# Decay rows of the later layers' mLSTM: three rounded terms and a one-pass product in place of an fp32 product

## The chip, the core and the metric

The kernel runs on one core of one Trainium2 chip. The time is device microseconds (us) of one launch, the median of three runs: 2769.44 us before the change (2768.34 to 2771.04).

The engines are named as in the profile: PE is TensorE's matmuls, PEld its weight loads, DVE is VectorE, ACT is ScalarE, POOL is GpSimd, SP is the engine that issues most DMAs.

## The reference, cut to what matters

The program is a first block (attention, retention, mixture of experts) and then two later layers of an mLSTM with sliding-window attention and a convolutional feed-forward. The change touches the mLSTM of the later layers. The reference writes it with chunks and a running state:

```python
bc = jnp.cumsum(chunks(log_f), axis=-1)
dlog = b_[..., :, None] - b_[..., None, :] + li_[..., None, :]
dlog = jnp.where(causal, dlog, -jnp.inf)
inter = b_ + m[..., None]
m_row = jnp.maximum(inter, jnp.max(dlog, axis=-1))
w_intra = jnp.exp(dlog - m_row[..., None])
s = jnp.einsum('bhtd,bhsd->bhts', q_, k_) * w_intra
h = num / jnp.maximum(jnp.abs(den), jnp.exp(-m_row))[..., None]
```

The kernel takes all 512 tokens at once. With b the running sum of log_f over the whole sequence and a = log_i - b, the weight of key s for query t is exp(a_s - max(0, running maximum of a up to t)) on and below the diagonal. So each of the four heads has one row of 512 numbers, minus that running maximum (the decay row), which must stand on all 128 partitions, and one column a_s per key tile, which goes in as the bias of the exponential.

## The kernel before

All work is written out by hand, engine by engine; nothing is scheduled by a tool. The same lists of steps (`project_steps`, `mlstm_steps`) are walked by PE, DVE and ACT, each with its own part of every step, and semaphores join them. An engine runs its instructions in the order written.

A later layer begins with projections. `project_pe` multiplies the normed tokens by the weight columns, in jobs of eight chunks of three products each (weights and tokens are split into a high and a low rounded part, so a product is three one-pass products, line 392). Between the chunks stand the steps of the sliding-window attention, eight pairs of two pieces: "scores" (PE line 673; DVE adds the mask, takes the maximum and its negative, lines 730 to 736; ACT takes the exponentials, line 762), "turn" (PE transposes the probabilities, line 689; DVE copies them out, line 752), "values" (PE line 708; ACT copies the result out, line 769) and "back" (PE line 718; ACT line 777). PE's turn of a piece waits for ACT's exponentials of that piece, ACT waits for DVE's negated maximum, and DVE has in its queue, between two pairs, whatever else the steps ask of it.

Two such other things concern the change. `gate_logs_dve` follows the last key tile and takes the log-sigmoid of the forget gates; its first instruction (line 2885) zeroes a row. `gate_rows_dve` at the "lf" step, between the masks of one pair and the copies and masks of the next, copies the forget row out of PSUM (line 2895), scans it (2897), subtracts (2898), scans the maximum (2899), forms the floor row (2900) and negates the maximum in place (2901, into `Y.top`, four partitions). The last of these counts up the semaphore `ranked`, for which only the "back" gate step of PE waits (line 2815).

Then comes `mlstm_pe`. Its "decays" steps spread the decay row of head k over 128 partitions: an fp32 product of a 4x128 table (one row of ones in row k) and `Y.top[0:4]` (line 3194). Decays 0 and 1 stand first, decay 2 ahead of the values of head 0, decay 3 behind them. DVE adds the causal mask to the diagonal blocks (line 3225), ACT takes the exponentials (lines 3304 and 3306), DVE multiplies the scores of PE line 3206 by them (line 3240), PE takes the values (line 3218) and DVE normalizes (lines 3252 to 3257). The steps of an output product (PE line 392) fill PE's time between them.

POOL makes the low parts of the weights (line 349), reading SBUF all the while, in pieces of 128x256.

Of the kernel before, what the change touches and what calls it, by code (L numbers as in the profile page):

```python
# [18 lines left out]
F32 = mybir.dt.float32  # L19
# [4 lines left out]
ALU = mybir.AluOpType  # L24
AX = mybir.AxisListType

P = 128
D = 1024
S = 512
# [31 lines left out]
MH = 4  # L61
CONV = 4
FCONV = 3
W_AK = 2056
W_GATES = 1536
W_AQ = 1544
# [15 lines left out]
def tables():  # L82

    p = np.arange(P)[:, None]
    parts = {"ident": np.eye(P), "eps": np.full((P, 1), EPS)}
    inv = (1.0 / (np.float32(10000.0) ** (np.arange(0, DH, 2, dtype=np.float32) / np.float32(DH)))).astype(np.float32)
    for name, token in (("nat", p + P * np.arange(NT)[None]),):
        ang = (token[:, :, None].astype(np.float32) * inv[None, None]).astype(np.float32)
        c, s = np.cos(ang), np.sin(ang)
        parts["cos_" + name] = np.concatenate([c, c], -1).reshape(P, -1)  # L90
        parts["sin_" + name] = np.concatenate([-s, s], -1).reshape(P, -1)
    j = np.arange(2 * P)[None]
    parts["mask_band"] = np.where(abs(j - HALF - p) <= HALF, 0, NEG)
    k = np.arange(P)[None]
    parts["mask_comb"] = np.where((k - p) % STRIDE == 0, 0, NEG)
    diff = p - (j - P)
    parts["mask_window"] = np.where((diff >= 0) & (diff < P), 0, NEG)
    parts["mask_causal_t"] = np.where(k >= p, 0, NEG)
    parts["before"] = (p < k) * 1.0
    parts["ones"] = np.ones((P, P))  # L100
    parts["expert_row"] = np.broadcast_to(np.arange(EXPERTS)[None], (P, EXPERTS))
    parts["token"] = p + P * np.arange(NT)[None]
    parts["spread"] = np.repeat((p == np.arange(MH)[None]).astype(np.float32), P, axis=1)
    rel = np.arange(STRIP)[None] - P - p
    row = np.arange(S)[None]
    from_middle = np.where(row < SPAN, SPAN - row, row - (SPAN - 1))
    parts["rel"] = np.concatenate([rel, from_middle * np.ones((P, 1))], 1)
    at = 0
    for name, a in parts.items():
        TABLES[name] = (at, a.shape[1])  # L110
        at += a.shape[1]
    return np.ascontiguousarray(np.concatenate([np.asarray(a, np.float32) for a in parts.values()], 1))
# [24 lines left out]
def build(nc, t, const, out):  # L137
    ctx = ExitStack()
    with ctx:
# [78 lines left out]
        Z = type("Sems", (), stage_sems)  # L218
# [6 lines left out]
        with ExitStack() as plain:  # L225
# [4 lines left out]
            h = plain.enter_context(nc.sbuf_tensor("h", [P, NT, D], F32))  # L230
            arena = plain.enter_context(nc.sbuf_tensor("arena", [P, ARENA], F32))
            extra = plain.enter_context(nc.sbuf_tensor("extra", [P, UNIT], F32))
# [6 lines left out]
        extra_r = sb("extra_r", [P, UNIT], F32R)  # L239
        cst = sb("cst", [P, KEPT])  # L240
        small = sb("small", [P, 512])
        ps = ctx.enter_context(nc.psum_tensor("ps", [P, 8, BANK], F32))

        def table(name):
            at, n = TABLES[name]
            return cst[:, at:at + n]
# [43 lines left out]
        current = {"l": None}  # L290
# [277 lines left out]
        class X:  # L568
# [7 lines left out]
            lay = Arena(arena)  # L576
# [588 lines left out]
        class R:  # L1165


            lay = Arena(arena, 8192 + 2 * BANK)
# [424 lines left out]
        class M:  # L1593
            lay = Arena(arena_r)
# [3 lines left out]
            lay = Arena(arena, at)  # L1598
# [128 lines left out]
        class E:  # L1727
# [4 lines left out]
            lay = Arena(arena)  # L1732
# [776 lines left out]
        class Y:  # L2509
# [40 lines left out]
            lay = Arena(arena_r)  # L2550
            mT = [(rows_r[:, 0:S], rows_r[:, S:2 * S]), (lay(S), lay(S)), (lay(S), lay(S)), (lay(S), lay(S))]

            ff = Arena(arena)
            act = ff(FB, S)
            acc = ff(2, 2, S)
# [327 lines left out]
        def gate_logs_dve(v, link):  # L2883
            work = [small[:, 96 + 16 * j:112 + 16 * j].rearrange("p (i h) -> p i h", i=NT) for j in range(3)]
            nc.vector.memset(Y.top[0:MH], 0.0)
            lf = Y.gates[:, :, MH:]
            log_sigmoid_dve(v, link, lf, work, lf, done=Z.biased)

        def gate_rows_dve(v, link, n):
            v.wait_ge(Z.proj_ready, n + 1)  # L2890
            if J.order[n][0] == "li":
                nc.vector.tensor_copy(Y.li[0:MH], ps[0:MH, dense_bank(n), :]).then_inc(Z.taken_dve, 1)
                v.wait_ge(Z.taken_dve, taken_count(n))
            elif J.order[n][0] == "lf":
                nc.vector.tensor_copy(Y.lf[0:MH], ps[0:MH, dense_bank(n), :]).then_inc(Z.taken_dve, 1)
                v.wait_ge(Z.taken_dve, taken_count(n))
                link(nc.vector.tensor_tensor_scan(Y.b[0:MH], Y.lf[0:MH], Y.top[0:MH], 0.0, ALU.add, ALU.add))
                link(nc.vector.tensor_tensor(Y.li[0:MH], Y.li[0:MH], Y.b[0:MH], ALU.subtract))
                link(nc.vector.tensor_tensor_scan(Y.top[0:MH], Y.li[0:MH], Y.li[0:MH], 0.0, ALU.max, ALU.max))
                link(nc.vector.scalar_tensor_tensor(out=Y.lf[0:MH], in0=Y.b[0:MH], scalar=-1.0, in1=Y.top[0:MH], op0=ALU.mult, op1=ALU.subtract))  # L2900
                nc.vector.tensor_scalar(Y.top[0:MH], Y.top[0:MH], -1.0, None, ALU.mult).then_inc(Z.ranked, 1)
            else:
                nc.vector.tensor_copy(acol_floor, ps[:, dense_bank(n), 0:2 * NT * MH])
                nc.vector.memset(Y.mv[:, :, :, DV:DV + 1], 1.0).then_inc(Z.taken_dve, 1)

        def project_dve(v, link):
            enter_dve(v, link)
# [257 lines left out]
                                        xnT_high[:, 4 * half:4 * half + 4, i * P:(i + 1) * P].bitcast(F32), ALU.subtract).then_inc(sems.x_low, 1)  # L3165

        def mlstm_pe(pe):
            spread = table("spread").rearrange("p (h k) -> p h k", h=MH)
            for what, k in mlstm_steps():
                if what == "chunk":  # L3170
                    a_product_pe(pe, k // 4, k % 4)
                elif what == "last":
                    m_product_pe(pe, k)
                elif what == "x_turn":
                    x_turn_pe(pe, k, X_BANKS[k], V)
                elif what == "up_front":
                    up_product_pe(pe, k, 0)
                elif what == "m_turn":
                    pe.wait_ge(Z.head_done, k + 1)
                    if k:  # L3180
                        pe.wait_ge(Z.turned_low, k)
                    else:
                        pe.wait_ge(Z.strip_ready, MH)
                    for i in range(NT):
                        ins = nc.tensor.transpose(ps[:, M_TURN_BANK, i * P:(i + 1) * P], Y.mo[:, i, k * DV:(k + 1) * DV], ident)
                    ins.then_inc(V.turned, 1)
                elif what == "decays":
                    if k >= 2:
                        pe.wait_ge(Z.strip_ready, k - 1)
                    elif k:  # L3190
                        projected_bank_taken(pe, DECAY_BANKS[1])
                    else:
                        pe.wait_ge(Z.turned_kept, 2 * NT)
                    nc.tensor.matmul(ps[:, DECAY_BANKS[k % 2], :], spread[0:MH, k, :], Y.top[0:MH, :], start=True, stop=True).then_inc(Z.strip_asked, 1)
                elif what == "scores":
                    m, part = k
                    done = 2 * (3 * m + part)
                    if done:
                        pe.wait_ge(V.scores_taken, done)
                    else:  # L3200
                        pe.wait_ge(qk_silu_done, 1)
                        pe.wait_ge(Z.out_low, NT)
                    for kt, at in SCORE_PARTS[part]:
                        for x in range(2):
                            r = half_of(x)
                            ins = nc.tensor.matmul(ps[:, SCORE_BANKS[x], at:at + S - kt * P], Y.qk[r, 2 + m, kt * P:(kt + 1) * P], Y.qk[r, m, kt * P:],
                                                   start=True, stop=True)
                            if kt == SCORE_PARTS[part][-1][0]:
                                ins.then_inc(V.scores_ready, 1)
                elif what == "values":  # L3210
                    pe.wait_ge(V.scores_taken, 6 * (k // 2) + 5 + k % 2)
                    if k:
                        pe.wait_ge(V.mixed_taken, k)
                    else:
                        pe.wait_ge(Z.mixed_taken, NT)
                    for i in range(NT):
                        for kt in range(i + 1):
                            ins = nc.tensor.matmul(ps[:, 5 + i // 2, (i % 2) * (DV + 1):(i % 2 + 1) * (DV + 1)], Y.w[:, k % 2, kt, i * P:(i + 1) * P],
                                                   Y.mv[:, kt, k, :], start=(kt == 0), stop=(kt == i))
                    ins.then_inc(V.mixed_ready, 1)  # L3220
# [695 lines left out]
```

## Time and profile before

| | us |
|---|---|
| median of three runs | 2769.44 |
| lowest and highest run | 2768.34, 2771.04 |
| span of the profiled execution | 2767.8 |
| median less that span | 1.6 |

The page gives the profiled execution by its span, from the first to the last instruction; its whole time is not listed apart. The layers are read from the timeline: layer 0's part around the change lies between 1655 and 1800 us, layer 1's between 2229 and 2374 us, with the same pattern 573.9 us later. In the timeline a row is one instruction or several alike in a row: its start, its time, engine, line, operation, what it writes and reads; in square brackets stands how long the engine was idle before and which instruction ended that.

### The profile page before, as it was taken

Reading aid. Unit: us, or ns where it says so; the run is one execution under the profiler, and the core shown is the slowest. Engines: PE = TensorE matmul, PEld = TensorE weight load, DVE = VectorE, ACT = ScalarE, POOL = GpSimd, SP = SyncE. Lnnn points to the kernel's source line nnn. Section 1 sums busy time; section 2 is a strip of 40 time slices with the busy share of each in tenths; the row PEclk is TensorE's granted clock in tenths of the full one; section 3 lists DMA queues with packets and bytes.
Section 4 is the critical chain, followed back from the end, with each engine's and each line's share of the span. In section 5 each row is a group of like instructions: output and inputs, shape, how many; then the busy total and the mean of one; then the engine's idle time right before and its main releaser. Section 6 shows DMA issues by size and latency. Waiting matters only on the chain.

```text
span 2767.8 us, 36753 instructions
## 1 busy us (share of the span) xinstructions
PE 2611.3 (94%) x14332; PEld 1851.6 (67%) x14332; DVE 1219.5 (44%) x2420; ACT 880.0 (32%) x1671; POOL 853.0 (31%) x1166
## 2 busy tenths in 40 slices
PE   9999999999988888888888899999999999999999
PEld 7888777888433333333333367788888887888887
DVE  6433745225643333333333357553441565644422
ACT  4433335322211111111111144553332446433332
POOL 5343434552000000000000043345555435345554
PEclk9999999999999999999999999999999999999999
DMA  4233122336999999999999951122332221123322
GB/s 163 75 105 105 67 76 77 104 122 253 414 428 427 429 428 428 428 429 429 428 429 427 426 184 68 43 92 92 95 115 94 90 100 61 62 91 107 106 92 76
DMA packets 128151, 571.99 MB, mean 207 GB/s; under 512 B 11152, under 2 KB 58640, under 8 KB 102928
## 3 DMA queue, kind: packets, MB, share of 16 engines
q1 hardware_dynamic: 122768, 560.82, 51.0%
q10 hardware_dynamic: 5248, 9.32, 1.1%
q8 instruction: 91, 1.49, 0.2%
q14 instruction: 44, 0.36, 0.0%
HBM read 565.86 MB, written 4.26 MB: 206 GB/s over the span
## 4 chain that ended last, share of the span: by engine, by line
PE 68%; DMA 23%; DVE 5%; ACT 2%; issue 1%; POOL 1%; SPq 0%; ACTq 0%; POOLq 0%; DVEq 0%
PE ps L392 42%; DMA wide<-in_moe_w 17%; PE ps L1577 8%; DMA arena<-in_moe_w 5%; PE ps L2098 4%; PE ps L2077 2%; PE ps L2067 1%; PE ps L2118 1%; PE ps L673 1%; PE ps L708 1%; PE ps L689 1%; PE ps L2084 1%; POOL ring_r L349 1%; PE ps L1353 1%; PE ps L937 0%
## 5 line engine op out<-in xcount | busy, mean ns | idle before, releaser
L349 POOL TENSOR_TENSOR ring_r<-ring,ring_r 128x256 fp32r<-128x256 f32 (+2 forms) x1136 | 834.3, 774 | 1819.2 <-ACT ring_r L332 1819.2
L392 PE MATMUL ps<-xnT_r,ring_r 128*128 128x512 f32 (+1 forms) x1664 | 484.0, 374 | 0.0
L392 PE MATMUL ps<-ring_r,xnT_r 128*128 128x512 f32 (+1 forms) x1296 | 412.5, 389 | 3.0 <-DVE xn_r L3164 2.5
L392 PEld LDWEIGHTS ps<-xnT_r,ring_r 128*128 128x128 f32 x1664 | 304.5, 188 | 56.5 <-issue 1.3
L392 PE MATMUL ps<-ring_r,arena_r 128*128 128x512 f32 x1392 | 325.3, 392 | 0.3 <-POOL ring_r L349 0.3
L392 PE MATMUL ps<-xn_r,ring_r 128*128 128x512 f32 (+1 forms) x832 | 310.2, 373 | 0.0
L332 ACT ACTIVATE ring_r<-ring 128x1024 fp32r<-128x1024 f32 (+2 forms) x284 | 272.0, 1025 | 89.8 <-DMA ring<-in_w_down 67.9
L392 PEld LDWEIGHTS ps<-ring_r,arena_r 128*128 128x128 f32 x1392 | 260.7, 188 | 57.7 <-issue 2.8
L392 PEld LDWEIGHTS ps<-ring_r,xnT_r 128*128 128x128 f32 x1296 | 250.8, 200 | 49.9 <-issue 5.7
L2098 PE MATMUL ps<-wide,arena 128*32 128x512 f32 x752 | 192.4, 658 | 93.4 <-DMA wide<-in_moe_w 93.4
L2098 PEld LDWEIGHTS ps<-wide,arena 128*32 128x32 f32 x752 | 53.3, 118 | 230.7 <-issue 230.7
L2115 DVE COPY arena<-ps 32x512 f32<-32x512 f32 x64 | 43.8, 684 | 328.6 <-PE ps L2098 328.5
L3493 DVE SCALAR_TENSOR_TENSOR arena<-ps,arena 128x511 f32<-128x511 f32 x88 | 65.9, 749 | 271.0 <-ACT arena L3509 271.0
L2112 ACT ACTIVATE arena<-ps 32x512 f32<-32x512 f32 x64 | 37.5, 585 | 447.1 <-PE ps L2098 447.1
L2077 PE MATMUL ps<-wide,arena 128*32 128x512 f32 x1536 | 176.8, 595 | 2.1 <-DMA wide<-in_moe_w 2.1
L392 PEld LDWEIGHTS ps<-xn_r,ring_r 128*128 128x128 f32 x832 | 156.7, 188 | 27.2
L392 PE MATMUL ps<-ring_r,h_r 128*128 128x512 f32 x392 | 153.5, 391 | 0.0
L3509 ACT ACTIVATE arena<-ps,arena 128x512 f32<-128x512 f32 x88 | 60.7, 690 | 291.3 <-PE ps L392 291.3
L2088 DVE TENSOR_REDUCE arena<-ps 128x128 f32<-128x512 f32 x128 | 82.5, 686 | 107.2 <-PE ps L2084 106.8
L2077 PEld LDWEIGHTS ps<-wide,arena 128*32 128x32 f32 x1536 | 44.8, 109 | 122.7 <-issue 106.6
L1577 PE MATMUL ps<-ring_r,xnT_r 128*128 128x512 f32 x384 | 124.9, 396 | 0.7 <-ACT arena L1035 0.7
L2118 PE MATMUL ps<-arena 128*128 128x512 f32 x256 | 120.2, 594 | 3.6 <-DVE h L2136 2.8
(407 smaller groups left out, 3491.0 us busy)
## 6 DMA issues: line engine op xcount, KB each, us to landing
wide<-in_moe_w SPq DMA_DIRECT2D x143, 2048.0 KB, 32.9
arena<-in_moe_w SPq DMA_DIRECT2D x46, 2048.0 KB, 32.9
ring<-in_w_in SPq DMA_DIRECT2D x22, 2048.0 KB, 8.3
ring<-in_w_up SPq DMA_DIRECT2D x20, 2048.0 KB, 8.5
ring<-in_w_down SPq DMA_DIRECT2D x10, 2048.0 KB, 7.7
ring<-in_w_in SPq DMA_DIRECT2D x16, 512.0 KB, 4.8
ring<-in_w_out SPq DMA_DIRECT2D x4, 2048.0 KB, 8.3
ring<-in_w_ret_branch SPq DMA_DIRECT2D x2, 2048.0 KB, 8.7
```

The source lines that it names most:

```text
L332: nc.scalar.activation(ring_r[:, 2 + q % 2, cols], unit_home(q)[:, cols], ACT.Copy).then_inc(half_high, 1)
L349: ins = nc.gpsimd.tensor_tensor(ring_r[:, q % 2, piece], ring[:, q % 2, piece], ring_r[:, 2 + q % 2, piece].bitcast(F32), ALU.subtract)
L392: ins = nc.tensor.matmul(bank, left, right, start=(start and k == 0), stop=(stop and k == 2))
L1577: ins = nc.tensor.matmul(ps[:, job_bank(n), 0:right.shape[1]], left, right, start=(x == 0), stop=(x == len(pairs) - 1))
L2077: res.append(nc.tensor.matmul(ps[g * CAP:(g + 1) * CAP, bank, :], xT[:, c, :], w[:, c, :], start=(c < 4), stop=(c >= KC - 4), tile_positio ...
L2088: return nc.vector.tensor_reduce(dst, ps[:, bank, :].rearrange("p (c g k) -> p c k g", c=FC, g=4), AX.X, ALU.add)
L2098: res.append(nc.tensor.matmul(ps[half * CAP:(half + 1) * CAP, bank, :], hT[:, c, :], w[:, c, half * BANK:(half + 1) * BANK], start=(c == 0 ...
L2112: return nc.scalar.activation(E.y[expert_rows(b), b // QUAD % 2, 0:BANK], ps[0:CAP, bank, :], ACT.Copy)
L2115: return nc.vector.tensor_copy(E.y[expert_rows(b), b // QUAD % 2, BANK:], ps[CAP:2 * CAP, bank, :])
L2118: return [nc.tensor.matmul(ps[:, bank + half, :], E.gated_T[0:rows_in, quad, i, :], E.y[0:rows_in, quad, half * BANK:(half + 1) * BANK], s ...
L3493: link(nc.vector.scalar_tensor_tensor(out=acc[:, 1:], in0=bank[:, 0:S - 1], scalar=taps[:, 1:2], in1=acc[:, 1:], op0=ALU.mult, op1=ALU.add))
L3509: nc.scalar.activation(Y.acc[:, j % 2, s_], ps[:, UP_BANKS[n % 8], :], ACT.Copy, scale=Y.fconv[:, s_ * FB + j, FCONV - 1:FCONV]).then_inc( ...
```

## The change

The decay row is no longer one row of fp32 numbers. It is split into three terms, each rounded to the one-pass format, whose sum is exact: the rounded negated maximum, the rounded rest, and what is left of the rest. They stand at partitions 0, 32 and 64 of a new area `top_r` in `extra_r`. The table `spread` gets its ones at those three places, and one one-pass product over 68 rows adds the three terms while it spreads them. DVE gets three more instructions at each "lf" step, and in layer 0 two more in `gate_logs_dve`, which copy the table into the one-pass format and zero the area. PE's instruction stands where it stood.

```diff
-    parts["spread"] = np.repeat((p == np.arange(MH)[None]).astype(np.float32), P, axis=1)
+    parts["spread"] = np.repeat(((p % QUADRANT == np.arange(MH)[None]) & (p < TOP_ROWS)).astype(np.float32), P, axis=1)
...
+            lay = Arena(extra_r)
+            spread = lay(MH * P)
+            top_r = lay(S)
+            top_rest = extra[:, lay.at:lay.at + S]
...
             nc.vector.memset(Y.top[0:MH], 0.0)
+            if current["l"] == 0:
+                nc.vector.tensor_copy(Y.spread, table("spread"))
+                nc.vector.tensor_scalar(Y.top_r, table("spread"), 0.0, None, ALU.mult)
...
-                nc.vector.tensor_scalar(Y.top[0:MH], Y.top[0:MH], -1.0, None, ALU.mult).then_inc(Z.ranked, 1)
+                split_top_dve(link)
...
+        def split_top_dve(link):
+
+            first, second, third = (slice(j * QUADRANT, j * QUADRANT + MH) for j in range(TOP_TERMS))
+            rest = Y.top_rest[second]
+            link(nc.vector.tensor_scalar(Y.top_r[first], Y.top[first], -1.0, None, ALU.mult))
+            link(nc.vector.scalar_tensor_tensor(out=rest, in0=Y.top[first], scalar=-1.0, in1=Y.top_r[first].bitcast(F32), op0=ALU.mult, op1=ALU.subtract))
+            link(nc.vector.tensor_copy(Y.top_r[second], rest))
+            nc.vector.tensor_tensor(Y.top_r[third], rest, Y.top_r[second].bitcast(F32), ALU.subtract).then_inc(Z.ranked, 1)
...
-                    nc.tensor.matmul(ps[:, DECAY_BANKS[k % 2], :], spread[0:MH, k, :], Y.top[0:MH, :], start=True, stop=True).then_inc(Z.strip_asked, 1)
+                    nc.tensor.matmul(ps[:, DECAY_BANKS[k % 2], :], spread[0:TOP_ROWS, k, :], Y.top_r[0:TOP_ROWS, :], start=True, stop=True).then_inc(Z.strip_asked, 1)
```

`link` makes DVE wait for the instruction just given before it goes on; `QUADRANT` is 32, `TOP_TERMS` 3, `TOP_ROWS` 68.

On DVE at the "lf" step, from the negated maximum of the pair before to the masks of the next (the scans are written as SCALAR_TENSOR_TENSOR in this list), before:

```order
L736 TENSOR_SCALAR small<-arena 128x2
L2895 COPY rows<-ps 4x512
L2897 SCALAR_TENSOR_TENSOR arena<-rows,arena 4x512
L2898 TENSOR_TENSOR rows<-rows,arena 4x512
L2899 SCALAR_TENSOR_TENSOR arena<-rows 4x512
L2900 SCALAR_TENSOR_TENSOR rows<-arena 4x512
L2901 TENSOR_SCALAR arena<-arena 4x512
L752 COPY arena<-ps 128x512 x2
L730 TENSOR_TENSOR arena<-ps,cst 128x512
```

The same place after (line numbers of the changed kernel, where 752 is 755 and 730 is 733):

```order
L739 TENSOR_SCALAR small<-arena 128x2
L2906 COPY rows<-ps 4x512
L2908 SCALAR_TENSOR_TENSOR arena<-rows,arena 4x512
L2909 TENSOR_TENSOR rows<-rows,arena 4x512
L2910 SCALAR_TENSOR_TENSOR arena<-rows 4x512
L2911 SCALAR_TENSOR_TENSOR rows<-arena 4x512
L2921 TENSOR_SCALAR extra_r<-arena 4x512
L2922 SCALAR_TENSOR_TENSOR extra<-arena,extra_r 4x512
L2923 CAST extra_r<-extra 4x512
L2924 TENSOR_TENSOR extra_r<-extra,extra_r 4x512
L755 COPY arena<-ps 128x512 x2
L733 TENSOR_TENSOR arena<-ps,cst 128x512
```

Three instructions have come between the negation and the copies of the next pair, in both layers.

On DVE at the head of `gate_logs_dve` in layer 0, before:

```order
L2868 TENSOR_TENSOR arena<-arena 128x128
L2885 MEMSET arena 4x512
L1143 TENSOR_SCALAR small<-arena 128x16
L1144 TENSOR_TENSOR small<-small,arena 128x16
L1147 TENSOR_SCALAR small<-small 128x16
```

And after:

```order
L2876 TENSOR_TENSOR arena<-arena 128x128
L2893 MEMSET arena 4x512
L2895 CAST extra_r<-cst 128x512
L2896 TENSOR_SCALAR extra_r<-cst 128x512
L1146 TENSOR_SCALAR small<-arena 128x16
L1147 TENSOR_TENSOR small<-small,arena 128x16
```

Two instructions on 128 partitions have come ahead of the log-sigmoid, in layer 0 alone.

## Rows read from the trace of the kernel before

**Rows 1.** The page: span, and the chain that ended last by engine.

```profile
span 2767.8 us, 36753 instructions
...
PE 68%; DMA 23%; DVE 5%; ACT 2%; issue 1%; POOL 1%; SPq 0%; ACTq 0%; POOLq 0%; DVEq 0%
```

**Rows 2.** Timeline of DVE around the "lf" step of layer 0.

```profile
1709.55 0.68 DVE L2898 TENSOR_TENSOR rows<-rows,arena 4x512 f32<-4x512 f32 x1
...
1711.51 1.04 DVE L2900 SCALAR_TENSOR_TENSOR rows<-arena 4x512 f32<-4x512 f32 x1
1712.59 0.84 DVE L2901 TENSOR_SCALAR arena<-arena 4x512 f32<-4x512 f32 x1
1713.35 1.27 DVE L752 COPY arena<-ps 128x512 f32<-128x512 f32 x2
...
1718.97 0.66 DVE L736 TENSOR_SCALAR small<-arena 128x2 f32<-128x2 f32 x1
...
1725.17 0.17 DVE L736 TENSOR_SCALAR small<-arena 128x2 f32<-128x2 f32 x1
```

**Rows 3.** Timeline of ACT, same place: exponentials of that pair's second piece.

```profile
1719.67 0.51 ACT L762 ACTIVATE arena<-arena,small 128x256 f32<-128x256 f32 x1 [1.69 <-DVE small L736]
```

**Rows 4.** Timeline of PE, same place.

```profile
1720.04 1.43 PE L689 MATMUL ps<-cst,arena 128*128 128x128 f32 x8
1721.78 0.66 PE L718 MATMUL ps<-cst,arena 128*128 128x128 f32 x4 [0.31 <-ACT arena L769]
```

**Rows 5.** Timeline of POOL, same place.

```profile
1710.33 12.71 POOL L349 TENSOR_TENSOR ring_r<-ring,ring_r 128x256 fp32r<-128x256 f32 x16 [25.32 <-ACT ring_r L332]
```

**Rows 6.** Timeline of DVE around `gate_logs_dve` of layer 0 and after it.

```profile
1657.76 0.48 DVE L2885 MEMSET arena<- 4x512 f32 x1 [0.16 <-DVE arena L2868]
...
1676.09 0.69 DVE L730 TENSOR_TENSOR arena<-ps,cst 128x512 f32<-128x512 f32 x1 [0.21 <-PE ps L673]
```

**Rows 7.** Timeline of PE: where it next waits in layer 0.

```profile
1683.94 0.66 PE L718 MATMUL ps<-cst,arena 128*128 128x128 f32 x4 [0.49 <-ACT arena L769]
```

**Rows 8.** Timeline of PE from the decays of layer 0 on.

```profile
1753.38 1.98 PE L3194 MATMUL ps<-arena,cst 4*128 4x512 f32 x4
1755.29 1.73 PE L3206 MATMUL ps<-arena 64*128 64x512 f32 x4
...
1761.58 1.14 PE L3206 MATMUL ps<-arena 64*128 64x384 f32 x8
...
1765.55 1.12 PE L3194 MATMUL ps<-arena,cst 4*128 4x512 f32 x2
1766.60 2.50 PE L3218 MATMUL ps<-arena,xn 128*128 128x129 f32 x20
...
1771.58 2.47 PE L3218 MATMUL ps<-arena,xn 128*128 128x129 f32 x20 [0.38 <-DVE arena L3257]
```

**Rows 9.** Timeline of PE, the same place of layer 1.

```profile
2329.18 1.13 PE L3206 MATMUL ps<-arena 64*128 64x512 f32 x4
2330.24 3.73 PE L392 MATMUL ps<-ring_r,arena_r 128*128 128x512 f32 x15
2335.01 1.14 PE L3206 MATMUL ps<-arena 64*128 64x384 f32 x8 [1.04 <-DVE xn L3240]
```

**Rows 10.** Timeline of ACT at the decays of layer 0.

```profile
1754.10 1.28 ACT L3295 ACT_TABLE_LOAD   x1
...
1755.73 0.40 ACT L3304 ACTIVATE xn<-arena,small 128x128 f32<-128x128 f32 x1
```

**Rows 11.** Timeline of DVE: the weighing of scores in layer 0.

```profile
1760.37 0.69 DVE L3240 SCALAR_TENSOR_TENSOR xn<-ps,xn 128x512 f32<-128x512 f32 x1 [1.50 <-ACT xn L3304]
...
1765.65 0.76 DVE L3240 SCALAR_TENSOR_TENSOR xn<-ps,xn 128x256 f32<-128x256 f32 x2 [1.49 <-PE ps L3206]
```

**Rows 12.** Busy time by stretch: PE, PEld, DVE, ACT, POOL, then granted clock.

```profile
1755.60:1759.10 3.50, 3.50 (x9) 1.76 (x6) 2.45 (x4) 3.38 (x12) 0.00 (x0) 0.51 0.13 22
...
2332.00:2374.00 42.00, 39.66 (x221) 30.23 (x220) 29.42 (x107) 18.51 (x40) 11.58 (x16) 1.00 0.13 50
```

More of the change, by code:

```diff
@@ L63 @@
 FCONV = 3
+QUADRANT = 32
+TOP_TERMS = 3
+TOP_ROWS = (TOP_TERMS - 1) * QUADRANT + MH
 W_AK = 2056
@@ L3167, in mlstm_pe @@
         def mlstm_pe(pe):
-            spread = table("spread").rearrange("p (h k) -> p h k", h=MH)
+            spread = Y.spread.rearrange("p (h k) -> p h k", h=MH)
             for what, k in mlstm_steps():
```

## The prediction

> **What bounds the kernel now.** I read the page first: the chain that ended last is PE for 68% of the span, DMA for 23%, DVE for 5% [rows 1]. The DMA part is the experts of the first block, which the change does not touch. In the two later layers PE is busy nearly throughout, so a change there is worth what it adds to PE's waits or takes from its queue. I then read the timelines of PE, DVE and ACT side by side at the three places that the change touches: the "lf" step, the head of the gate logs in layer 0, and the decays.
>
> At the "lf" step DVE has no idle time. It runs the forget row's scans, the floor row, the negation, and then at once the copies and masks of the next attention pair [rows 2]. ACT takes that pair's last exponentials 0.04 us after DVE's last negated maximum ends (1718.97 + 0.66 = 1719.63, then 1719.67) [rows 2, 3]. PE starts the pair's transposes at 1720.04, takes 1.43 us for eight, the second piece of four not being there yet, and then waits 0.31 us more for line 718, whose input ACT copies behind those exponentials [rows 4]. So before the change PE already waits, for a little, on exactly the DVE chain to which the change adds. Layer 1 repeats this 573.9 us later to within 0.02 us. The slack against a longer DVE chain is nil.
>
> **The change, part by part.**
>
> *Three more DVE instructions at each "lf" step (both layers).* The durations here are not DVE's alone. POOL works through sixteen subtractions from 1710.33 to 1723.04 [rows 5], and DVE's SBUF instructions inside this stretch are long: line 2900 takes 1.04 us while line 2898, also with two SBUF inputs of 4x512, took 0.68 just before POOL began; line 736 takes 0.66 inside and 0.17 once POOL has finished [rows 2]. The excess is 0.36 and 0.49 us; POOL's pieces are some 0.7 us apart (12.71 / 16 = 0.79 with the waits in it), and an instruction that follows its predecessor at once finds POOL in the middle of a new piece. I take 0.45 as the wait of one chained instruction.
>
> The four instructions, each waited for by the next, with 0.04 us between (line 2900 ends at 1711.51 + 1.04 = 1712.55, line 2901 starts at 1712.59): the rounding negation is line 2901 with another place to write, 0.84 [rows 2]; the rest, with two SBUF inputs, 0.68 + 0.45 = 1.13; the rounding of the rest, a one-source instruction of the same size as line 2901, 0.84; the last subtraction, two SBUF inputs, 1.13. Sum 3.94 + 3 x 0.04 = 4.06. Before, the next copy started 0.76 after line 2901 did (1712.59 to 1713.35) [rows 2]. So the copies and masks of the next pair start 4.06 - 0.76 = **3.3 us later**. Bounds: without any wait on POOL, 0.45 (the 0.84 less 0.39) + 0.68 + 0.45 + 0.68 + 0.12 = 2.38, so 1.6 us later; with the longest wait that a two-source instruction could meet, a whole piece of 0.79, and the same for the others, 4 x 0.79 + 2 x 0.68 + 2 x 0.4 + 0.12 = 5.4, so 4.7. I stay at 3.3, near line 2900 and 2901, which are the same forms at the same place.
>
> Does PE feel it in full? The pair's exponentials, transposes and line 718 all move with DVE's last negation, and PE waits for them today; behind line 718 stand only PE's own products, in order. So yes: 2 x 3.3 = **+6.6 us**. POOL's sixteen pieces end some 1.5 us later (three more instructions in their way) but their products are needed by the "mv" jobs only, at 1730.97 and later, 8 us off. The "back" gate step that waits for `ranked` stands at 1739.70, more than 20 us behind. Both hide their delay fully, and would cost at most that delay if PE were that much earlier.
>
> For the rounding of the rest, no row shows an SBUF-to-SBUF copy of this size. The Trainium skill, "VectorE: DVE Perf Modes", section "Mode 2×_2P — use both read ports for one tensor", says that such a copy of fp32 moves two elements per cycle from SBUF and one from PSUM; "SBUF — State Buffer" says that an operation of that mode, and one with two SBUF inputs, shuts POOL out and is shut out by it for a whole instruction. By these pages all four instructions queue with POOL, and the sum would be the 3.3 that the rows give; were the copy at one element per cycle, an estimate from the first page would add 0.27 us per layer. No run here shows which.
>
> *Two DVE instructions on 128x512 at the head of layer 0's gate logs.* POOL is idle there. Nearest row: the MEMSET of 4x512 in front, 0.48 us [rows 6]; from above a mask of 128x512 out of PSUM, 0.69 [rows 6]. So 0.8 (an instruction's last 0.08 lies beside the next, as with line 2901's 0.84 and 0.76) to 1.4, and I take 0.8, since these read and write SBUF as the MEMSET does. Every mask of the next three pairs moves by that until 1676.09, where DVE had waited 0.21 for PE [rows 6]; 0.6 us is left and goes through masks and exponentials to line 718 at 1683.94, where PE waits 0.49 already [rows 7]. Cost: **+0.6** (0.6 to 1.2), once.
>
> *The eight decay products.* One fp32 product is two instructions: 1.05 us from the start of decay 2 to the start of the next product (1765.55 to 1766.60), and 1.91 for decays 0 and 1 together (1753.38 to 1755.29) [rows 8]. One-pass products of 512 columns follow each other in 0.25 us (fifteen in 3.73) [rows 9]. That is 0.7 to 0.8 us saved for each, 6 us for eight, if all of it counted. Below nothing it can't go: the instruction is one of the two that were there. It does not:
>
> Decays 0 and 1 are not what the strips wait for. ACT loads its exponential table from 1754.10 to 1755.38, and line 3304 starts at 1755.73 behind that [rows 10]. In layer 1 PE then waits 1.04 us at the next scores for DVE's weighing [rows 9], so PE being 1.4 us earlier only makes that wait longer: 0. In layer 0 PE comes later, because the granted clock is 0.51 from 1755.60 to 1759.10 [rows 12]; DVE's weighing ends at 1760.37 + 0.69 = 1761.06 and PE starts the scores at 1761.58 [rows 8, 11]. Being earlier is worth 0.5 there.
>
> Decay 2 stands directly ahead of the values of head 0. These also need the first weighing that starts at 1765.65, of two in 0.76 us [rows 11], so they could start at about 1766.1 and not at 1766.60 [rows 8]: 0.5 in each layer. Decay 3 runs while DVE normalizes head 0, and PE waits 0.38 us for that behind it [rows 8]: 0. Together **-1.5 us**.
>
> Sum: +6.6 + 0.6 - 1.5 = +5.7, on a span of 2767.8 us [rows 1], with 1.6 around it that stays: 2769.44 + 5.7 = 2775.1. I put the forecast at **2775.1 us**, 0.21% slower. With 0.2 us more or less of wait on each of its eight slowed instructions this case runs from 2773.5 to 2776.7.
>
> **The rivals.**
>
> *The clock falls behind the longer wait* (0.22). Between the first transposes and line 718 PE would stand idle for some 3.6 us (3.3 and the 0.31) with one short piece of work inside, in each layer. For it: in layer 0 the granted clock fell to half, 1.2 GHz, right behind the decays, in which PE did little [rows 12]. Against: the 1.04 us wait of layer 1 [rows 9] left it at 2.4 GHz, a granted clock of 1.00 from 2332 to 2374 [rows 12]. Price: from the scores of the decays to the next scores PE took 1761.58 - 1755.29 = 6.29 us under the low clock and 2335.01 - 2329.18 - 1.04 = 4.79 without it [rows 8, 9], so 1.5 for one fall. Time with one fall 2776.7, with one in each layer 2778.2. The Trainium skill, "TensorE: Matmul & The Clock Gate", in its table "Why this matters for your kernels", warns of idle gaps between bursts of matmuls for this reason; it speaks against this change.
>
> *The new instructions don't wait on POOL* (0.10): 1.6 us per layer, so 3.2 + 0.6 - 1.5 = +2.3, 2771.7.
>
> *Every decay product counts* (0.05), if PE and not ACT's table load holds the strips: -6.0 for -1.5, which with +6.6 and +0.6 gives 2770.6.
>
> *The product is not one-pass* (0.05), and stays two instructions: the 1.5 falls away, 2776.6.
>
> *Faster: PE's wait does not move* (0.04). If line 718 and the transposes are held by something other than DVE's last negation, PE's own earlier values for instance, the 3.3 us stay beside other work; this decides itself by whether ACT starts the exponentials of that pair behind DVE again. Then +0.6 - 1.5 is left, 2768.5, and if every product counted as well, 2764.0. Against it stand the 0.04 us between DVE's end and ACT's start [rows 2, 3].
>
> **How the numbers follow.** 0.54 is left for the forecast. About 0.2%, 5.5 us, is what a measurement of this kernel can tell from no change, and the forecast lies just above that: of its 0.54 I count 0.31 as slower and 0.23 as same. Slower: 0.31 + 0.22 + 0.05 = 0.58. Same: 0.23 + 0.10 + 0.05 = 0.38. Faster: 0.04. The range leaves out the last and the two cases near 2771, 0.19 in all, and reaches over one fall of the clock and two: 2772.8 to 2778.6.
>
> **What would show it.** In the profile after: four DVE instructions at the "lf" step of 0.8 to 1.2 us each, the copies behind them 3.3 us later against line 2900's start; PE waiting about 2.5 us or more at the second half of the transposes and at line 718 in both layers; the first weighed scores of layer 1 preceded by a PE wait of some 2.4 us where it was 1.04; one record for each decay product where there were two; a granted clock of 1.0 (2.4 GHz) behind the decays of layer 0, and perhaps half of that behind line 718. The prediction is wrong if the new instructions take 0.4 to 0.7 us each, or if PE's wait at line 718 stays below 1 us.

## The result

The changed kernel takes 2780.79 us (median of five runs, 2780.28 to 2782.93) against 2769.44 before (also of five runs, 2768.34 to 2771.04): a ratio of 1.0039, 95% interval 1.0029 to 1.0050, so 11.35 us slower. That is the forecast's direction, at twice its size, and above the range. The profiled execution took 2780.41, with a span of 2778.6 where it was 2767.8 [rows 1], 10.8 us more. The page after, its span, its busy times, and the engines' shares of the chain that ended last:

```profile
span 2778.6 us, 36745 instructions
...
PE 2612.2 (94%) x14324; PEld 1854.6 (67%) x14324; DVE 1222.8 (44%) x2428; ACT 879.8 (32%) x1671; POOL 854.2 (31%) x1166
...
PE 68%; DMA 23%; DVE 5%; ACT 2%; issue 1%; POOL 0%; SPq 0%; ACTq 0%; DVEq 0%
```

The page hardly moved: eight PE records fewer (14332 before), eight DVE instructions more (2420 before), the same chain. The stretches tell more. The "lf" step of layer 0 on DVE, which answers to [rows 2] (start, duration, engine, line, operation, out<-in; some rows left out). Lines 2921 to 2924 are the split, 755 the next pair's copy, 738 and 739 the small ends of its two masks (752, 735 and 736 before):

```profile
1712.92 0.84 DVE L2921 TENSOR_SCALAR extra_r<-arena 4x512 fp32r<-4x512 f32 x1
1713.79 1.10 DVE L2922 SCALAR_TENSOR_TENSOR extra<-arena,extra_r 4x512 f32<-4x512 f32 x1
1714.93 0.84 DVE L2923 CAST extra_r<-extra 4x512 fp32r<-4x512 f32 x1
1715.81 1.11 DVE L2924 TENSOR_TENSOR extra_r<-extra,extra_r 4x512 fp32r<-4x512 f32 x1
1716.96 1.29 DVE L755 COPY arena<-ps 128x512 f32<-128x512 f32 x2
...
1719.72 0.59 DVE L738 TENSOR_TENSOR arena<-arena 128x2 f32<-128x2 f32 x1
1720.35 0.65 DVE L739 TENSOR_SCALAR small<-arena 128x2 f32<-128x2 f32 x1
...
1723.08 0.65 DVE L739 TENSOR_SCALAR small<-arena 128x2 f32<-128x2 f32 x1
```

The copy starts 4.04 us after the negation, where it was 0.76: 3.28 later, as worked out ahead. But the pair's last negated maximum starts 10.16 after the negation, where it was 6.38 (1718.97 - 1712.59 in [rows 2]): 3.78 later. Most of the missing half microsecond is in line 738, whose counterpart took 0.17 at this place before and now takes 0.59, POOL being at work both times. PE behind it, in answer to [rows 4] (the bracket is the idle time ahead and what ended it):

```profile
1719.34 1.09 PE L711 MATMUL ps<-arena 128*64 128x128 f32 x16
1722.18 0.66 PE L692 MATMUL ps<-cst,arena 128*128 128x128 f32 x4 [1.75 <-ACT arena L765]
1724.92 1.11 PE L692 MATMUL ps<-cst,arena 128*128 128x128 f32 x4 [2.08 <-ACT arena L765]
1725.88 1.12 PE L721 MATMUL ps<-cst,arena 128*128 128x128 f32 x4
1726.93 2.08 PE L676 MATMUL ps<-arena 64*128 64x256 f32 x8
```

PE stands still twice, with four transposes in between. Behind the second wait everything takes nearly twice its time: four transposes 1.11 us instead of 0.66, eight score products (line 676) 2.08 instead of 1.13. The row of each stretch shows PE's busy time, the granted clock, and the DMA's share and rate:

```profile
1722.00:1727.00 5.00, 2.74 (x14) 0.64 0.01 3
1727.00:1734.00 7.00, 7.00 (x28) 0.77 0.25 51
...
1762.00:1772.00 10.00, 7.51 (x29) 0.83 0.56 210
...
2302.00:2310.00 8.00, 6.40 (x27) 0.79 0.00 0
...
2345.00:2355.00 10.00, 9.83 (x43) 0.68 0.13 52
```

Two of these stretches in the kernel before:

```profile
1722.00:1727.00 5.00, 5.00 (x28) 1.00 0.24 46
...
2302.00:2310.00 8.00, 8.00 (x52) 1.00 0.48 206
```

So the granted clock fell to its lower level, 1.2 GHz, at the pair's transposes in both layers, and once more at the decays of both. In layer 1 it had been 1.00 at the decays before; in layer 0 it had fallen there before the change too, from 1755.60 to 1759.10 [rows 12]. The decays of layer 1 on PE, in answer to [rows 9]:

```profile
2337.26 0.62 PE L3214 MATMUL ps<-extra_r 68*128 68x512 f32 x2
2337.81 1.13 PE L3226 MATMUL ps<-arena 64*128 64x512 f32 x4
2338.87 3.72 PE L395 MATMUL ps<-ring_r,arena_r 128*128 128x512 f32 x15
2345.08 2.08 PE L3226 MATMUL ps<-arena 64*128 64x384 f32 x8 [2.49 <-DVE xn L3260]
2347.09 4.21 PE L395 MATMUL ps<-ring_r,arena_r 128*128 128x512 f32 x9
```

Decays 0 and 1 take 0.55 us to the first scores instead of 1.91, and PE waits 2.49 for the weighing instead of 1.04: all of it, and a little more, turns into waiting. The nine dense products behind it take 4.21 us; in the kernel before they took 2.34.

All this goes into one table, which the experiments fill further down. It takes two stretches from PE's timeline in each layer: from the first gate transposes (line 2820 before, 2828 after) to decay 0 (line 3194, 3214), and from there to the first transposes of the normalized rows (line 3151, 3171), whose place in the order is the same in all kernels. In us:

| kernel | gates to decay 0: layer 0 | layer 1 | decay 0 to rows: layer 0 | layer 1 |
|---|---|---|---|---|
| before | 57.51 | 57.49 | 63.67 | 62.54 |
| after | 63.16 | 62.36 | 62.96 | 64.14 |
| one extra instruction | 60.62 | 59.06 | 62.84 | 62.97 |
| three extra instructions | 63.10 | 62.27 | 62.95 | 62.70 |
| after, PE's wait filled | 61.21 | 61.22 | 62.94 | 62.95 |
| after, both waits filled | 61.22 | 61.24 | 62.52 | 62.52 |
| one term | 57.43 | 57.41 | 62.96 | 62.97 |
| late negation, fp32 product | 56.64 | 56.64 | 62.94 | 63.83 |
| late split | 56.54 | 56.54 | 62.94 | 62.95 |
| late split, wait filled | 56.54 | 56.54 | 62.48 | 62.48 |
| late split, early table | 56.54 | 56.54 | 61.45 | 61.18 |
| late negation, early table | 56.64 | 56.64 | 63.67 | 64.25 |

Before to after: the gates of layer 0 start 0.33 later, a difference that stands since the experts of the first block, in code that is the same; then +5.65, -0.71, and -0.16 to the gates of layer 1; then +4.87, and from decay 0 to the end +0.79 (1.60 in the decays' part, half of it given back behind that). Sum 10.77.

### The profile page after: what moved, and what is told of

The parts are those of the page before. It is cut to its first block, busy times and chain, and to the rows that moved or that the text cites. A ratio compares the mean times of both kernels' runs of the same rounds, so it can differ in the third digit from the quotient of the medians.

```text
span 2778.6 us, 36745 instructions
## 1 busy us (share of the span) xinstructions
PE 2612.2 (94%) x14324; PEld 1854.6 (67%) x14324; DVE 1222.8 (44%) x2428; ACT 879.8 (32%) x1671; POOL 854.2 (31%) x1166
## 4 chain that ended last, share of the span: by engine, by line
PE 68%; DMA 23%; DVE 5%; ACT 2%; issue 1%; POOL 0%; SPq 0%; ACTq 0%; DVEq 0%
PE ps L395 42%; DMA wide<-in_moe_w 16%; PE ps L1580 8%; DMA arena<-in_moe_w 6%; PE ps L2101 4%; PE ps L2080 2%; PE ps L2070 1%; PE ps L2121 1%; PE ps L676 1%; PE ps L711 1%; PE ps L692 1%; PE ps L2087 1%; PE ps L1356 1%; PE ps L940 0%; POOL ring_r L352 0%
```

## The experiments

Two explanations stood against each other. Theory S: the longer DVE chain makes PE stand still, the granted clock falls behind that, and both together are the loss. Rival P: a good part of it sits at the decays, in the product or the strips.

| kernel | median us | ratio to before, 95% interval |
|---|---|---|
| three extra instructions | 2779.77 | 1.0037, 1.0023 to 1.0051 |
| one term | 2768.85 | 0.9999, 0.9990 to 1.0008 |
| after, PE's wait filled | 2776.61 | 1.0027, 1.0016 to 1.0037 |
| late split | 2767.19 | 0.9992, 0.9983 to 1.0001 |
| one extra instruction | 2774.66 | 1.0018, 1.0009 to 1.0027 |
| late negation, fp32 product | 2768.53 | 0.9995, 0.9986 to 1.0004 |
| late split, wait filled | 2766.88 | 0.9991, 0.9982 to 1.0000 |
| after, both waits filled | 2775.97 | 1.0025, 1.0015 to 1.0035 |
| late split, early table | 2765.10 | 0.9985, 0.9976 to 0.9994 |
| late negation, early table | 2768.70 | 0.9996, 0.9987 to 1.0005 |

The kernel before ran beside each group: 2768.98 for the first four, 2769.58 for the next four, 2769.69 for the last two.

**Three extra instructions**, and the rest as before:

```diff
-nc.vector.tensor_scalar(Y.top[0:MH], ..., -1.0, ...).then_inc(Z.ranked, 1)
+link(nc.vector.tensor_scalar(Y.top[0:MH], ..., -1.0, ...))
+link(nc.vector.scalar_tensor_tensor(out=rest, in0=Y.top[0:MH], ...))
+link(nc.vector.tensor_copy(second, rest))
+nc.vector.tensor_tensor(third, rest, second, ...).then_inc(Z.ranked, 1)
```

> The kernel before with three further DVE instructions of the same forms behind the negation, whose results nobody reads; the fp32 product and its input stay. Theory S: the whole loss at the lf step is here: 2769.4 + 2 x 3.7 + 3.0 = 2779.8. The prediction's own term, without any fall of the clock: 2769.4 + 6.6 = 2776.0. Rival P: below 2776, the rest being the product's.

Measured: 2779.77, with 63.10 and 62.27 from the gates to decay 0, as in the changed kernel. That is 10.8 us more than the kernel before, so nearly the whole loss is made without the new product. P falls.

**One term**: the other half of the change.

```diff
-split_top_dve(link)
+nc.vector.tensor_scalar(Y.top_r[0:MH], Y.top[0:MH], -1.0, ...).then_inc(Z.ranked, 1)
```

> The changed kernel with the first of the three terms alone, so DVE runs one instruction as before; the other two rows stay zero, so the decays are those of the rounded maximum and the two smaller terms are left out. It shows the one-pass product and the two setup instructions by themselves. The prediction: -1.5 + 0.6, 2768.5. Theory S, from the trace of the changed kernel (its second half of layer 0 gained 0.4, that of layer 1 lost 1.1, where the granted clock falls behind PE's longer wait for the weighing): 2769.4 + 0.7 = 2770.1. Rival P: 2773 or more.

Measured: 2768.85, no difference from 2768.98. Product and setup together neither gain nor lose here, with the clock falling at the decays of both layers (0.86 from 1762 to 1772, 0.84 from 2335 to 2345).

**PE's wait filled**, in the changed kernel:

```diff
+if fill:
+    pe.wait_ge(Z.probs_kept, A.n0 + n - 1)
+    for _ in range(fill):
+        nc.tensor.transpose(ps[:, A.turn_bank[n % 2], 0:P], ident, ident)
 pe.wait_ge(Z.probs_ready, A.n0 + n + 1)
```

> The changed kernel with idle transposes of the identity on PE, 14 and 17 of them (about 1.5 and 1.8 us), in front of the two halves of the pair's transposes where PE stands still; they go to the bank that is written next. Theory S with the clock as part of it: the waits stay as long, the granted clock stays at 1.00 (2.4 GHz) behind them, and the time falls by some 3.0 to 2777.8. If the clock has no part in it, or falls for another reason: 2780.8.

Measured: 2776.61, 4.2 us less than the changed kernel (3.7 if each is taken against its own kernel before). The granted clock of the same stretches, with the idle transposes in PE's busy time:

```profile
1722.00:1727.00 5.00, 4.42 (x35) 1.00 0.00 0
1727.00:1734.00 7.00, 7.00 (x46) 1.00 0.54 180
...
2302.00:2310.00 8.00, 7.69 (x42) 1.00 0.39 124
```

From the gates to decay 0 it takes 61.21 and 61.22: the stall alone, without the clock, is 61.21 - 57.50 = 3.7 us in each layer, the same in both. What the clock added is the rest, 63.16 - 61.21 = 1.95 in layer 0 and 62.36 - 61.22 = 1.14 in layer 1, 3.1 together. Why it is more in layer 0 can be read from the rows of the changed kernel. As an estimate from the granted clock, 0.64 over 5 us and 0.77 over 7 make some 6.8 us at half clock in layer 0: 3.6 of them lie before 1727.00, so the first 1.5 are still in PE's wait, which ends at 1724.92; 0.79 over 8 us makes some 3.4 in layer 1. The other 1.1 of the 4.2 is in layer 1's decays, where the low clock happened to last shorter (62.95 instead of 64.14).

**Late split**: the split moved into DVE's 9.7 us of idle time behind the third normalized tile.

```diff
-link(nc.vector.scalar_tensor_tensor(out=Y.lf[0:MH], ...))
-split_top_dve(link)
+nc.vector.scalar_tensor_tensor(out=Y.lf[0:MH], ...).then_inc(Z.ranked, 1)
...
+if i == NT - 1:
+    v.wait_ge(Z.ranked, 1)
+    split_top_dve(link)
...
+pe.wait_ge(Z.ranked, 2)    # decay 0
```

> The changed kernel with the four split instructions moved: `ranked` is counted at the floor row, and the split runs in DVE's long idle time after the third normalized tile, waited for by decay 0. Theory S (the split delays the next pair's masks, PE stands still for 3.7 us in each layer, and the granted clock falls behind that): both stalls (2 x 3.7) and what the low clock costs behind them (about 2.0 in layer 0 and 1.0 in layer 1) go, and moving the negation too gives some 0.3 per layer: 2780.8 - 7.4 - 3.0 - 0.6 = 2769.8. Rival P (a good part of the 11 us sits at the decays and behind them, in the product or the strips): the stalls go without the clock's part and the time stays above 2773.

Measured: 2767.19, lower than expected: the stall and the falls behind it are gone, and the first stretch is 0.95 shorter than before the change, where 0.3 was put in. The split on DVE there, with POOL idle:

```profile
1734.14 0.41 DVE L2920 TENSOR_SCALAR extra_r<-arena 4x512 fp32r<-4x512 f32 x1
1734.59 0.68 DVE L2921 SCALAR_TENSOR_TENSOR extra<-arena,extra_r 4x512 f32<-4x512 f32 x1
1735.30 0.42 DVE L2922 CAST extra_r<-extra 4x512 fp32r<-4x512 f32 x1
1735.75 0.68 DVE L2923 TENSOR_TENSOR extra_r<-extra,extra_r 4x512 fp32r<-4x512 f32 x1
```

The same four instructions took 0.84, 1.10, 0.84 and 1.11 beside POOL: 0.42 or 0.43 more each, all four alike.

**One extra instruction**, to see whether the cost grows evenly:

```diff
+nc.vector.tensor_copy(extra_r[32:32 + MH, 512:1024], Y.top[0:MH]).then_inc(Z.ranked, 1)
```

> The kernel before with one further DVE instruction behind the negation (a copy with rounding, as the third of the split; its result is not read). It asks whether the cost grows evenly with the delay or jumps with the clock. If PE feels the delay in full and the granted clock stays at 1.00 behind so short a wait: 0.84 + 0.04 per layer, 2 x 0.88 = 1.8, 2770.8. Theory S with the clock falling behind any wait at this place: a third of the 7.4 and the whole 3.0 more, 2774.4. If there is slack after all: 2769.0.

Measured: 2774.66, 5.1 us more than before, for two instructions of 0.84. In layer 1 the first stretch grew by 1.57 with the clock at 1.00, where 0.88 was put in. The rows on DVE show the rest (line 735 took 0.16 at this place before):

```profile
2290.84 0.84 DVE L2902 CAST extra_r<-arena 4x512 fp32r<-4x512 f32 x1
2291.71 1.29 DVE L752 COPY arena<-ps 128x512 f32<-128x512 f32 x2
...
2294.35 0.74 DVE L735 TENSOR_TENSOR arena<-arena 128x2 f32<-128x2 f32 x1
```

Layer 0 grew by 3.11, because there the clock fell too. PE's waits at the transposes (total, count, longest: 1.7 in each layer), and behind them the granted clock in the stretches of layer 0 and layer 1:

```profile
PE ps L689 <- ACT arena L762: 3.3, 2, 1.7
```

```profile
1727.00:1734.00 7.00, 7.00 (x34) 0.86 0.50 161
...
2302.00:2310.00 8.00, 8.00 (x53) 1.00 0.63 221
```

Theory S's sum is nearly met, but by other terms: there is no slack, the delay grows on its way through the masks to 1.57, and the clock fell in one layer of two, for 1.54. There is luck in it too: in the profiled execution the gates of layer 0 start 1.21 later than before (1697.09 for 1695.88), in code that is the same.

**Late negation, fp32 product** has the late split's edit without the split:

```diff
-nc.vector.tensor_scalar(Y.top[0:MH], ..., -1.0, ...).then_inc(Z.ranked, 1)
...
+if i == NT - 1:
+    v.wait_ge(Z.ranked, 1)
+    nc.vector.tensor_scalar(Y.top[0:MH], ..., -1.0, ...).then_inc(Z.ranked, 1)
```

> The kernel before with its negation moved to DVE's idle time, as the split was in the run with the late split; the fp32 product stays. It divides the 1.8 us by which that run was under the kernel before. If the gain there came from taking the negation off the masks' path (PE waited 0.31 at the copy of the output for it, and the chain is 0.8 shorter): 2769.0 - 1.5 = 2767.5, and the product gives next to nothing. If it came from the product: 2769.0.

Measured: 2768.53, between the two. The first stretch shows it better than the median: 56.64 against 57.50, so 0.86 of the 0.95 per layer is the negation's. For neither of the two kernels is the difference from the kernel before clear of the noise: both intervals reach past 1.

**Wait at the decays filled**, in the late split and, with the other filler, in the changed kernel:

```diff
+if done == 2:
+    for _ in range(20):
+        nc.tensor.transpose(ps[:, 5, 0:P], ident, ident)
 pe.wait_ge(V.scores_taken, done)
```

> The kernel with the late split and twenty idle transposes of the identity (some 2.1 us) ahead of the second scores of the decays, where PE waits 2.5 us for the first weighing in both layers and the granted clock falls behind the wait. Theory S: the wait stays, the clock stays at 1.00, and what the low clock cost behind it comes back, 1.3 in layer 0 and 1.5 in layer 1: 2767.2 - 2.8 = 2764.4. If the chain of DVE and ACT behind the scores holds PE there, not its own speed: 2767.2.

> The changed kernel with idle transposes at both places, ahead of the two halves of the pair's transposes and ahead of the second scores of the decays. Theory S: the whole part of the clock goes, and what is left of the 11 us is the stall of PE less what the product gives: 2776.6 - 2.8 = 2773.8, near the prediction without its clock rival plus 0.45 per layer for the masks' slower small instructions, less the setup's 0.6. If the falls at the decays cost nothing: 2776.6.

Measured: 2766.88 and 2775.97, a gain of 0.3 and 0.6 where 2.8 was expected (0.9 and 1.2 if each kernel is taken against the kernel before that ran beside it). The clock did stay at 1.00, but the time was not PE's to gain. PE's timeline in layer 0 of the late split with the filler; line 3229 is the scores:

```profile
1760.34 1.14 PE L3229 MATMUL ps<-arena 64*128 64x384 f32 x8 [0.31 <-DVE xn L3263]
...
1777.78 1.14 PE L3229 MATMUL ps<-arena 64*128 64x384 f32 x8 [1.54 <-DVE xn L3263]
```

Without the filler PE did not wait at the later of these scores; now it waits 1.54 there for DVE. Of the 1.5 us or so that a fall costs PE here, 0.45 per layer arrives at the rows (62.94 to 62.48), 0.9 in all. Theory S was wrong at this place: behind the decays the chain through DVE and ACT ends last.

**Early table**: the prediction named ACT's table load as what holds the first strips. One exponential of a single column, ahead of the third turned tile, moves that load into ACT's idle time.

```diff
+if k == 2:
+    nc.scalar.activation(small[:, 30:31], table("eps"), ACT.Exp)
 a.wait_ge(Z.out_turned, k + 1)
```

> The kernel with the late split, and on ACT one exponential of a single column ahead of the third turned tile of the attention's output, so that ACT loads its exponential table in idle time there and not (1.28 us) between the last projection's copy and the strips. The prediction said that this table load, and not PE, holds the first strips, so that decays 0 and 1 being shorter is worth little. If so, the strips start 1.28 earlier in each layer now: 2767.2 - 2.6 = 2764.6, and some 0.9 less if the shorter wait of PE keeps the granted clock at 1.00. If something else holds the strips or the values behind them: 2767.2.

> The same early table load in the kernel with the late negation and the fp32 product. If PE's two-instruction product is what comes late next, only some 0.4 us of the 1.28 are gained in each layer (the first strip can start behind DVE's first mask, which ended 0.5 before ACT did): 2768.5 - 0.8 = 2767.7, and the one-pass product is worth about 3 with the table out of the way, where it was worth 1.3 at most with it. If the product has no part: 2768.5 - 2.6 = 2765.9.

Measured: 2765.10, near what was expected, and 2768.70, above both values that were. The profiled execution of the second was the slowest of its eleven, 2771.38. ACT with the late split, and with the fp32 product, at the first strip (line 3326, 3306):

```profile
1749.85 1.28 ACT L3014 ACT_TABLE_LOAD   x1
...
1754.13 0.21 ACT L3317 ACTIVATE small<-small 128x16 f32<-128x16 f32 x1
1754.60 0.40 ACT L3326 ACTIVATE xn<-arena,small 128x128 f32<-128x128 f32 x1 [0.26 <-DVE arena L3247]
```

```profile
1756.72 0.40 ACT L3306 ACTIVATE xn<-arena,small 128x128 f32<-128x128 f32 x1 [1.08 <-DVE arena L3227]
```

With the one-pass product the second scores start 6.55 us after decay 0 instead of 7.83, the whole 1.28 earlier, and the decays' stretch takes 61.45 and 61.18. With the fp32 product ACT waits 1.08 for DVE's first mask, which waits for PE; layer 1's second scores come 7.28 after decay 0, where the kernel before had 7.74, and a later fall of the clock (0.83 from 2352 to 2362) takes that back. So the one-pass product is worth something once the split is out of the way and the table is loaded early: 3.6 us between these two medians, the different falls of the clock included. The version with late split and early table is below both kernels, 0.15% under the kernel before.

## Why the prediction missed

*The split's instructions*: right. 0.84, 1.10, 0.84 and 1.11 against 0.84, 1.13, 0.84 and 1.13, and the copies start 3.28 later against 3.3. Away from POOL the chain is 0.41 + 0.68 + 0.42 + 0.68, near the lower bound that was given. The open point was the rounding copy: it takes 0.42 alone and 0.84 beside POOL, like the one-source negation and unlike the two-source forms (0.68 and 1.11). This agrees with what was cited from the Trainium skill, "VectorE: DVE Perf Modes", section "Mode 2×_2P — use both read ports for one tensor".

*"Does PE feel it in full? So yes: 2 x 3.3"*: a term mis-sized, 3.72 in each layer by the run with PE's wait filled, 7.4 for 6.6. The step took everything behind the split as moved by the same amount. A chain that is moved against POOL's pieces takes longer or shorter at other instructions; here a small one grew from 0.17 to 0.59.

*The clock*: the step that failed most. The fall at the longer wait was priced rightly in all, 3.0 for two against a measured 1.95 + 1.14, but it got 0.22 and stayed out of the sum. What was held against it was that a wait of 1.04 in layer 1 left the clock at 2.4 GHz [rows 9, 12]. That wait is not a like case for 3.6 us of standing still with one short piece inside; no row spoke against a fall behind so long a wait, and this rival should have been the forecast, with 2778.2, which is still 2.6 short. The warning of the Trainium skill, "TensorE: Matmul & The Clock Gate", table "Why this matters for your kernels", is borne out here: the filled run differs in those gaps, and the clock stays up.

*Setup*: 0.6 expected, nothing measured. DVE is later by 0.62 at line 1146, but by line 739 all of it is gone:

```profile
1676.84 0.68 DVE L733 TENSOR_TENSOR arena<-ps,cst 128x512 f32<-128x512 f32 x1
...
1678.28 0.19 DVE L738 TENSOR_TENSOR arena<-arena 128x2 f32<-128x2 f32 x1
1678.50 0.67 DVE L739 TENSOR_SCALAR small<-arena 128x2 f32<-128x2 f32 x1
```

0.21 went into DVE's wait at line 730 [rows 6], as worked out, and some 0.4 at line 738, which took 0.57 here before and takes 0.19 now. PE's wait for the output's copy stays at 0.49, 0.35 later than [rows 7], which is the difference with which the layers began.

*The decay products*: -1.5 expected, 0.75 in each layer. Where no fall disturbs it, the decays' stretch takes 62.54 with the fp32 product in the kernel before (layer 1), and 62.70 to 62.97 in five more stretches of the table (both layers with one and with three extra instructions, layer 0 with the late negation); with the one-pass product it takes 62.48 to 62.52, in the two kernels where this wait is filled. So the product is worth between next to nothing and 0.5 per layer; what makes the fp32 stretches differ is not settled by these runs. For decays 0 and 1 the step was right, down to the wait of 2.4 (2.49). The half microsecond for decay 2 was the error: with the wait filled, the values of head 0 do start 12.39 after decay 0 instead of 12.76, and those of head 1 17.06 instead of 17.59, but the next scores come at 25.27 instead of 25.33: PE had waited there for DVE before the change already, in layer 1 of the kernel before

```profile
2352.59 1.14 PE L3206 MATMUL ps<-arena 64*128 64x384 f32 x8 [1.07 <-DVE xn L3240]
```

and 1.54 are waited now (above). The step stopped at the first instruction that came earlier and did not follow to the next wait. In layer 0 the fall at the decays did not go away as expected, it came later, at PE's longer wait (0.83 from 1762 to 1772); and in layer 1 a new one came, which the prediction did not have.

With what was measured the sum reads 7.4 + 3.1 - 0.1 (decays' parts, and what lies between and behind them: -0.71 - 0.16 + 0.79) + 0.33 at the start = 10.8.

## What to carry over

An instruction that is added to a chain on which TensorE waits costs its duration beside its neighbours, what the moved chain meets next, and, if TensorE stands still as long as here (3.7 us), a stretch at half clock as well. So price the fall with the stall, and look for a place where the engine idles first: the same four instructions cost 11 us at the "lf" step and nothing 20 us later. A shortened product is worth only what remains at the next wait behind it; here it was worth half a microsecond per layer at most until ACT's table load was out of its way.

## What was not expected of the hardware

- The granted clock fell behind a PE wait of 2.49 us at the decays in both layers of the late split (0.87 in 1762 to 1772, and 0.86 in 2328 to 2337), stayed at 1.00 behind one of 1.21 in the early-table run, and behind waits of the same 1.7 us (one extra instruction) it fell in one layer and not in the other. In layer 0 of the kernel before it fell behind the decays with no wait of PE just ahead of it [rows 8, 12]. So the length of a wait alone does not decide, and what does is not settled by these runs.
- A fall does not always cost the same: 1.95 and 1.14 us at the same wait in the two layers, where the low clock lasted some 6.8 and 3.4 us, and of 1.5 at the decays only 0.45 reaches the end of the stretch.
- A TENSOR_TENSOR of 128x2 on DVE took 0.16 us with POOL idle; while POOL worked it took 0.16 to 0.19 at some places and 0.57 to 0.74 at others. So a shift of a chain by a fraction of a microsecond adds or takes away 0.4 to 0.6.
